# The recurrence's eight rounds in pairs around the four output quarters, in a fused attention, recurrence and mixture-of-experts layer

## The chip, the cores and the metric

The kernel runs on one core of one Trainium2 chip. The metric is the device time of one execution in microseconds (us), as the median of several runs of the same program. One more execution was recorded by the hardware profiler; all rows shown here come from it. TensorE (PE in the profile, with its weight loads as PEld) does the matrix products and the transposes, VectorE (DVE) and ScalarE (ACT) the element-wise work, GpSimd (POOL) and SyncE (SP) mostly issue transfers.

## What is computed

The reference is one layer of a hybrid encoder for a prompt of 1024 rows plus 16 meta rows and a sample stream of 64 rows. The part that matters here, cut to its lines:

```python
z = hn @ w_in
cq, ckv_pre, kr_pre, hq, hf, hi, hg = jnp.split(z, ...)
o_lat = attend(q_lat, q_rope, ckv, krope)                        # 8 heads, masked softmax
o_mla = jnp.einsum('bshc,chv->bshv', o_lat, w_uv).reshape(B, S, MLA_WIDTH)
o_hg, s_new = _hgrn2(hq, hf, hi, hg, lb, hg_gnorm, s0)           # 4 heads, gated recurrence
h = h + jnp.concatenate([o_mla, o_hg], axis=-1) @ w_o
h = h + _hier_moe(_rmsnorm(h, ffn_norm), ...)
# in _gated_scan, per block:
attn = jnp.einsum('bthk,bshk,btshk->bhts', qb, kb, decay)        # pairs of tokens within a block
S_new = jnp.exp(bL)[..., None] * S + jnp.einsum('bshk,bshv->bhkv', kb * jnp.exp(bL[:, None] - b), vb)
```

The kernel computes the recurrence's token-to-token weights without exponentials of sums: it builds them over doubling distances (1, 2, 4, ... 64 tokens), one distance a round.

## The kernel before

The rows are cut into nine tiles of up to 128 rows: first the short tile (64 sample rows and 16 meta rows), then the eight prompt tiles, here called tile 0 to tile 7. The kernel has an input phase, an attention phase and an expert phase, each closed by a barrier of all engines. Only the attention phase, about 276 us to 816 us of the profiled execution, has to do with the change.

One list, `STEPS`, sets the order of that phase. Every engine walks the same list in order and does its share of each step (ScalarE walks a copy, `STEPS_ACT`, in which the softmax of heads 2 to 7 stands behind the next transposes). Nothing is reordered at run time; an engine whose next instruction must wait keeps all that stands behind it waiting. For the tile at place `i` of the order the list mixes three tiles' work:

- for tile `i` itself, eight heads. `score` (TensorE L1062: one to two products of 512 columns or fewer), then on VectorE a small memset of the mask, a maximum (L1274, L1275) and the negated maximum (L1277), then on ScalarE the exponentials (L882 for the row, L888 for the 16 meta columns). Two heads later `attn`: TensorE transposes the probabilities (L915), ScalarE (L640) or VectorE (L687) copies them to SBUF, and TensorE multiplies them by the values (L933), with the products one group behind the transposes.
- for tile `i - 1`, the output projection in four quarters: `wot` in head 1 (eight transposes L915; ScalarE writes the high parts, L649; VectorE the low parts, L652), and `wo` in heads 2, 3, 5 and 7 (12 products of 512 columns: L1103, L1104, L1107; VectorE adds the result to the residual, L1288). The weights of a quarter are brought anew from DRAM by GpSimd (L784, L785) when the quarter before the last is done.
- for tile `i + 1`, the recurrence: eight rounds `h`, numbered 0 to 7. Rounds 0 and 1 are L1005 on TensorE and L1180, L1182 on VectorE (round 1 also scales keys and queries for the next distance, L1158, L1202); rounds 2 to 7 are L1011 on TensorE and L1194 (or L1192), L1158, L1202 on VectorE. All rounds write PSUM bank 7, so a round's products wait until VectorE has read the round before (`s_b7free`), and, from round 2 on, until it has scaled keys and queries (`s_lvl`).

`score`, `wo` and a few others share two pairs of PSUM banks in turn: each waits until the step two places earlier in that list has been read. In head 6 stands `q`, the projection of the next tile's queries (L985), read by ScalarE (L869). `hf` in head 0 (VectorE L1213) finishes the recurrence's output of tile `i`.

In the kernel before, each head `hd` of the tiles at places 0 to 7 has exactly one round, `h` number `hd`, behind `score` and behind the quarter, where there is one, and ahead of `attn`. The last tile has none. `WO_AT` holds the heads of the quarters:

```python
WO_AT = [{2: 0, 3: 1, 5: 2, 7: 3}] * (NT - 1) + [{2: 0, 3: 1, 4: 2, 5: 3}]
```

Of the kernel before, what the change touches and what calls it, by code (L numbers as in the profile page):

```python
# [21 lines left out]
NT = 9  # L22
# [80 lines left out]
def hybrid_layer(nc, x_prompt, x_sample, cache_ckv, cache_krope, state_hgrn, meta_tokens, attn_norm, w_in, q_norm,  # L103
# [294 lines left out]
    def levels(c):  # L398
        return LEVELS[:6] if c == LAST else LEVELS


    def rounds(i):

        return len(levels(ORDER[i])) + 1
# [20 lines left out]
    def ahead(t):  # L425

        return 0 if t in SPLIT_META else META
# [21 lines left out]
    def wo_split(quarter, chunks):  # L449
        return [("ws", 0, 4 * quarter + c) for c in chunks]  # L450

    WO_AT = [{2: 0, 3: 1, 5: 2, 7: 3}] * (NT - 1) + [{2: 0, 3: 1, 4: 2, 5: 3}]
    KN = [(0, 512), (512, 512), (1024, T + PAST - 1024)]
    KB_OF = [range(0, 4), range(4, 8), range(8, KB)]
    STEPS = [("kb", kb, 0) for kb in KB_OF[2]] + [("hs", 0, 0)]
# [10 lines left out]
    for i in range(NT):  # L466
        if not ahead(ORDER[i]):
            STEPS.append(("meta", i, 0))
        for hd in range(MH):
            if i == 0:  # L470
                STEPS += [("kn", hd, 0), ("kn", hd, 1)]
            if i == 0 and hd == 6:
                STEPS.append(("v", hd, 0))
            STEPS.append(("score", i, hd))
            if i == 0 and hd != 6:
                STEPS.append(("v", hd, 0))
            side = ({1: "wot"} if i + 1 < NT else {1: "wot", 6: "sq", 7: "hn"}).get(hd)
            if hd == 0:
                STEPS.append(("hf", i, 0))
            if i and side:  # L480
                STEPS.append((side, i - 1, 0))
            if i and hd in WO_AT[i]:
                STEPS.append(("wo", i - 1, WO_AT[i][hd]))
            if hd == 6 and i + 1 < NT:
                STEPS.append(("q", i + 1, 0))
            if i + 1 < NT and hd < rounds(i + 1):
                STEPS.append(("h", i + 1, hd))
            if hd >= 2:
                STEPS.append(("attn", i, hd - 2))
            if i == 0:  # L490
                STEPS += wo_split(hd // 2, range(hd % 2 * 2, hd % 2 * 2 + 2))
        STEPS.append(("attn", i, 6))
        if 0 < i < NT - 1:
            STEPS.append(("sq", i - 1, 0))
        STEPS.append(("attn", i, 7))
        if 0 < i < NT - 1:
            STEPS.append(("hn", i - 1, 0))
        if i:
            STEPS.append(("hnt", i - 1, 0))
        if i + 1 < NT:  # L500
            STEPS.append(("hk", i + 1, 0))
        STEPS.append(("mpv", i, 0))
        if i + 1 < NT:
            STEPS.append(("ho", i + 1, 0))
        STEPS.append(("mpw", i, 0))
        if i + 1 < NT:
            STEPS.append(("qt", i + 1, 0))
            if i + 2 < NT:
                STEPS.append(("hs", i + 2, 0))
        if i:  # L510
            STEPS.append(("rt", i - 1, 0))
# [20 lines left out]
    for st in STEPS:  # L532
        kind, i, hd = st
# [1752 lines left out]
```

## Time and profile before

| | before |
|---|---|
| median of 3 runs | 1212.54 us (1211.82 to 1216.86) |
| profiled execution, its own time | 1210.7 us |
| span in the profile | 1208.8 us |
| TensorE busy | 1069.8 us (88%) |
| VectorE busy | 698.1 us (58%) |
| ScalarE busy | 524.3 us (43%) |
| GpSimd busy | 344.7 us (29%) |
| attention phase of prompt tiles 0 to 6 | about 369 us to 740 us |

The profiled execution's own time is 1.9 us more than its span and 1.8 us under the median of the runs. In the rows, "[0.65 <-ACT arena L888]" behind an instruction says that its engine sat idle 0.65 us before it, and whose work was taken to have released it. The product times overlap, so the distance from one group's start to the next one's start is a truer cost on TensorE than the duration.

### The profile page before, as it was taken

Reading aid. Unit: us, or ns where it says so; the run is one execution under the profiler, and the core shown is the slowest. Engines: PE = TensorE matmul, PEld = TensorE weight load, DVE = VectorE, ACT = ScalarE, POOL = GpSimd, SP = SyncE. Lnnn points to the kernel's source line nnn. Section 1 sums busy time; section 2 is a strip of 40 time slices with the busy share of each in tenths; the row PEclk is TensorE's granted clock in tenths of the full one; section 3 lists DMA queues with packets and bytes.
Section 4 is the critical chain, followed back from the end, with each engine's and each line's share of the span. In section 5 each row is a group of like instructions: output and inputs, shape, how many; then the busy total and the mean of one; then the engine's idle time right before and its main releaser. Section 6 shows DMA issues by size and latency. Waiting matters only on the chain.

```text
span 1208.8 us, 18220 instructions
## 1 busy us (share of the span) xinstructions
PE 1069.8 (88%) x5777; PEld 861.7 (71%) x5777; DVE 698.1 (58%) x1326; ACT 524.3 (43%) x1025; POOL 344.7 (29%) x368
## 2 busy tenths in 40 slices
PE   5999999998887888999999999983999999999950
PEld 4889889975455777777778777772777777877840
DVE  4330610127665667566565655438777787777867
ACT  4432421213432323223233333312777788888823
POOL 3100510000641111111111111201556565656655
PEclk9999999999998899999999999996999999999985
DMA  8340141131669577564655543844889877877667
GB/s 276 111 162 1 44 144 51 45 103 35 224 220 367 207 255 257 203 243 144 222 198 189 189 144 132 301 182 145 278 298 319 281 262 259 283 244 256 252 235 277
DMA packets 105764, 242.83 MB, mean 201 GB/s; under 512 B 15248, under 2 KB 63840, under 8 KB 95456
## 3 DMA queue, kind: packets, MB, share of 16 engines
q0 software_dynamic: 23328, 122.17, 28.5%
q1 hardware_dynamic: 81312, 117.42, 28.5%
q10 hardware_dynamic: 1056, 2.36, 0.6%
q8 instruction: 39, 0.64, 0.2%
q14 instruction: 29, 0.24, 0.1%
HBM read 243.31 MB, written 48.94 MB: 242 GB/s over the span
## 4 chain that ended last, share of the span: by engine, by line
PE 57%; DMA 12%; DVE 10%; issue 8%; ACT 6%; SPq 5%; POOL 2%; POOLq 0%; DVEq 0%; ACTq 0%
DMA below<-in_w 8%; PE ps L1062 4%; PE ps L2176 4%; PE ps L2178 4%; PE ps L2177 4%; PE ps L915 4%; PE ps L933 3%; PE ps L1011 3%; PE ps L1103 3%; SPq L1413 3%; PE ps L1104 3%; PE ps L1107 3%; PE ps L2171 3%; PE ps L2170 3%; PE ps L2172 3%
## 5 line engine op out<-in xcount | busy, mean ns | idle before, releaser
L1829 DVE TENSOR_TENSOR low<-below,high 128x1024 fp32r<-128x1024 f32 x128 | 156.2, 1257 | 35.7 <-ACT high L1526 35.7
L1625 PE MATMUL ps<-high 128*128 128x512 f32 x384 | 156.0, 406 | 10.7 <-DVE low L1839 7.1
L1501 POOL TENSOR_TENSOR low<-below,high 128x1024 fp32r<-128x1024 f32 x62 | 129.0, 2081 | 94.5 <-ACT high L1546 93.5
L1627 PE MATMUL ps<-high,low 128*128 128x512 f32 x384 | 150.7, 392 | 0.0
L1626 PE MATMUL ps<-low,high 128*128 128x512 f32 x384 | 150.3, 391 | 0.0
L1526 ACT ACTIVATE high<-below 128x1024 fp32r<-128x1024 f32 x128 | 130.1, 1069 | 38.7 <-DMA below<-in_w 38.5
L640 ACT ACTIVATE arena<-ps 128x512 f32<-128x512 f32 (+8 forms) x100 | 50.0, 510 | 178.3 <-PE ps L915 177.9
L784 POOL DMA_DIRECT2D high<-wo_dram x34 | 18.7, 551 | 287.5 <-PE ps L1107 276.9
L915 PE MATMUL ps<-arena 128*128 128x128 f32 (+4 forms) x613 | 93.8, 275 | 7.3 <-ACT arena L640 2.2
L1625 PEld LDWEIGHTS ps<-high 128*128 128x128 f32 x384 | 72.5, 189 | 27.8 <-issue 11.3
L933 PE MATMUL ps<-arena 128*128 128x64 f32 (+2 forms) x624 | 83.4, 269 | 6.3 <-DVE arena L687 2.7
L1062 PE MATMUL ps<-arena 96*128 96x512 f32 (+3 forms) x192 | 79.2, 523 | 10.7 <-ACT arena L888 6.5
L915 PEld LDWEIGHTS ps<-arena 128*128 128x128 f32 (+4 forms) x613 | 70.8, 148 | 24.3 <-issue 16.9
L2176 PE MATMUL ps<-high 128*128 128x512 f32 (+3 forms) x216 | 84.0, 389 | 3.1 <-DVE low L2218 3.1
L933 PEld LDWEIGHTS ps<-arena 128*128 128x128 f32 (+2 forms) x624 | 77.6, 190 | 10.6 <-DVE arena L687 3.9
L1627 PEld LDWEIGHTS ps<-high,low 128*128 128x128 f32 x384 | 72.4, 188 | 16.0
L882 ACT ACTIVATE arena<-ps,arena 80x320 f32<-80x320 f32 (+8 forms) x72 | 51.3, 713 | 74.4 <-DVE arena L1277 45.2
L2178 PE MATMUL ps<-high,low 128*128 128x512 f32 (+3 forms) x216 | 82.8, 383 | 0.0
L2028 POOL TENSOR_SCALAR arena<-arena 128x1 f32<-128x1 f32 (+7 forms) x33 | 10.6, 320 | 252.7 <-ACT arena L864 95.4
L2177 PE MATMUL ps<-low,high 128*128 128x512 f32 (+3 forms) x216 | 82.6, 382 | 0.0
L1626 PEld LDWEIGHTS ps<-low,high 128*128 128x128 f32 x384 | 72.7, 189 | 13.2
L1546 ACT ACTIVATE high<-below 128x1024 fp32r<-128x1024 f32 x64 | 67.7, 1060 | 23.3 <-DMA below<-in_w 23.3
(251 smaller groups left out, 2219.0 us busy)
## 6 DMA issues: line engine op xcount, KB each, us to landing
below<-in_w SPq DMA_DIRECT2D x256, 256.0 KB
high<-wo_dram POOLq DMA_DIRECT2D x36, 1024.0 KB, 5.9
low<-wo_dram POOLq DMA_DIRECT2D x36, 1024.0 KB, 8.2
below<-in_w POOLq DMA_DIRECT2D x64, 512.0 KB
y_dram<-arena SPq DMA_DIRECT2D x32, 512.0 KB, 4.7
arena<-in_x_prompt SPq DMA_DIRECT2D x15, 512.0 KB
below<-in_w_in SPq DMA_DIRECT2D x14, 512.0 KB, 7.6
out<-arena SPq DMA_DIRECT2D x9, 512.0 KB, 2.7
```

The source lines that it names most:

```text
L915: ins = pe.transpose(ps[0:width, 4 + g % 2, n * P:n * P + rows], src, ident[0:rows, 0:rows])
L933: ins = pe.matmul(ps[0:R, 6, hd * VD:(hd + 1) * VD], p_t[0:w, ip % 2, n, 0:R], v_rows[0:w, kb, hd * VD:(hd + 1) * VD], start=hd == 0 and g ...
L1062: ins = pe.matmul(ps[0:R, bank + n // 512, 0:m], q_t[0:QD, hd, 0:R], k_t[0:QD, hd, k0 + n:k0 + n + m], start=True, stop=True)
L1501: pool.tensor_tensor(w2_lo[s % UN][:, c], w2_in[:, c], w2_hi[s % UN][:, c].bitcast(F32), ALU.subtract).then_inc(s_w2lo, 1)
L1526: act.activation(chunk(w13_hi[j], c), chunk(w13_in, c), ACT.Copy).then_inc(s_w13hi, 1)
L1625: pe.matmul(out, x_hi, w_hi, start=start, stop=False)
L1626: pe.matmul(out, x_hi, w_lo, start=False, stop=False)
L1627: return pe.matmul(out, x_lo, w_hi, start=False, stop=stop)
L1829: dve.tensor_tensor(chunk(w13_lo[j], c), chunk(w13_in, c), chunk(w13_hi[j], c).bitcast(F32), ALU.subtract).then_inc(s_w13lo, 1)
L2176: pe.matmul(out, x_hi[:, kc, toks], wh[:, kc, 0:nn], start=kc == 0, stop=False)
L2177: pe.matmul(out, x_hi[:, kc, toks], wl[:, kc, 0:nn], start=False, stop=False)
L2178: ins = pe.matmul(out, x_lo[:, kc, toks], wh[:, kc, 0:nn], start=False, stop=kc == KC - 1)
```

## The change

In tiles 0 to 6 (places 1 to 7) the rounds of the next tile's recurrence no longer stand one in each head. The head of quarter `p` has round `2p` ahead of the quarter and round `2p + 1` behind it; heads 0, 1, 4 and 6 have no round. The quarters stay in heads 2, 3, 5 and 7. Place 0, in which there is no quarter, keeps one round in each head, and the last tile has no rounds. No instruction is added or removed; since five lines are added, every later line has a number five higher.

```diff
             if i and hd in WO_AT[i]:
-                STEPS.append(("wo", i - 1, WO_AT[i][hd]))
+                part = WO_AT[i][hd]
+                if i + 1 < NT:
+                    STEPS.append(("h", i + 1, 2 * part))
+                STEPS.append(("wo", i - 1, part))
+                if i + 1 < NT:
+                    STEPS.append(("h", i + 1, 2 * part + 1))
             if hd == 6 and i + 1 < NT:
                 STEPS.append(("q", i + 1, 0))
-            if i + 1 < NT and hd < rounds(i + 1):
+            if i == 0 and hd < rounds(i + 1):
                 STEPS.append(("h", i + 1, hd))
```

TensorE at the start of tile 4, heads 0 to 2, before: score (two products), round 0 (L1005), score, the eight transposes of `wot`, round 1, score, and the first product of quarter 0.

```order
L1062 MATMUL ps<-arena 128x512
L1062 MATMUL ps<-arena 128x144
L1005 MATMUL ps<-arena 128x256 x2
L1062 MATMUL ps<-arena 128x512
L1062 MATMUL ps<-arena 128x144
L915 MATMUL ps<-arena 128x128 x8
L1005 MATMUL ps<-arena 128x256 x2
L1062 MATMUL ps<-arena 128x512
L1062 MATMUL ps<-arena 128x144
L1103 MATMUL ps<-high 128x512
```

The same place of the changed kernel (L1067 is the old L1062, L920 the old L915, L1010 the old L1005, L1108 the old L1103):

```order
L1067 MATMUL ps<-arena 128x512
L1067 MATMUL ps<-arena 128x144
L1067 MATMUL ps<-arena 128x512
L1067 MATMUL ps<-arena 128x144
L920 MATMUL ps<-arena 128x128 x8
L1067 MATMUL ps<-arena 128x512
L1067 MATMUL ps<-arena 128x144
L1010 MATMUL ps<-arena 128x256 x2
L1108 MATMUL ps<-high 128x512
```

Round 0 moved from behind the first score to behind the third, and round 1 from behind the transposes to behind quarter 0.

VectorE at the same place, before, from `hf` (L1213) to the end of round 1's first two instructions:

```order
L1213 SCALAR_TENSOR_TENSOR arena<-arena 128x128 x4
L1180 TENSOR_TENSOR arena<-ps,arena 128x256
L1182 COPY_PREDICATED arena<-arena,ps 128x128
L1274 MEMSET ps 64x64
L1275 TENSOR_REDUCE arena<-ps 128x1
L1277 TENSOR_SCALAR arena<-arena 128x1
L652 TENSOR_TENSOR low<-ps,high 128x512 x2
L1180 TENSOR_TENSOR arena<-ps,arena 128x256
L1182 COPY_PREDICATED arena<-arena,ps 128x128
```

And in the changed kernel (L1218 is `hf`, L1279 to L1282 the maximum, L657 the low parts, L1185 and L1187 a round, L1293 the residual's addition of quarter 0):

```order
L1218 SCALAR_TENSOR_TENSOR arena<-arena 128x128 x4
L1279 MEMSET ps 64x64
L1280 TENSOR_REDUCE arena<-ps 128x1
L1282 TENSOR_SCALAR arena<-arena 128x1
L657 TENSOR_TENSOR low<-ps,high 128x512 x2
L1279 MEMSET ps 64x64
L1280 TENSOR_REDUCE arena<-ps 128x1
L1282 TENSOR_SCALAR arena<-arena 128x1
L1185 TENSOR_TENSOR arena<-ps,arena 128x256
L1187 COPY_PREDICATED arena<-arena,ps 128x128
L1293 TENSOR_TENSOR arena<-arena,ps 128x512
L1185 TENSOR_TENSOR arena<-ps,arena 128x256
```

The maxima of heads 1 and 2 moved ahead of round 0, and the reading of round 0 now stands behind the low parts.

TensorE from `q` of head 6 to the start of quarter 3 in the same tile, before:

```order
L985 MATMUL ps<-arena 128x384 x4
L1011 MATMUL ps<-arena 96x64 x4
L915 MATMUL ps<-arena 128x128 x3
L933 MATMUL ps<-arena 128x64 x2
L915 MATMUL ps<-arena 128x128 x2
L933 MATMUL ps<-arena 128x64 x3
L1062 MATMUL ps<-arena 128x512
L1062 MATMUL ps<-arena 128x144
L1103 MATMUL ps<-high 128x512
```

And in the changed kernel:

```order
L990 MATMUL ps<-arena 128x384 x4
L920 MATMUL ps<-arena 128x128 x3
L938 MATMUL ps<-arena 128x64 x2
L920 MATMUL ps<-arena 128x128 x2
L938 MATMUL ps<-arena 128x64 x3
L1067 MATMUL ps<-arena 128x512
L1067 MATMUL ps<-arena 128x144
L1016 MATMUL ps<-arena 96x64 x4
```

Round 6 moved from ahead of head 6's transposes to behind head 7's score.

## Rows read from the trace of the kernel before

**Rows 1.** Windows (stretch, length, busy per engine, clock, DMA): tile 0, tile 5.

```profile
370.00:410.00 40.00, 32.25 (x178) 24.10 (x179) 24.12 (x81) 9.97 (x43) 6.39 (x13) 0.91 0.89 313
617.00:676.00 59.00, 56.77 (x365) 46.40 (x365) 37.16 (x94) 19.62 (x57) 7.13 (x13) 1.00 0.54 188
```

**Rows 2.** TensorE's waits, 370 to 810 us: total us, times, longest.

```profile
PE ps L1062 <- ACT arena L888: 6.5, 9, 1.4
PE ps L1103 <- ACT arena L888: 4.4, 8, 0.7
PE ps L1005 <- DVE arena L1182: 3.5, 7, 1.4
...
PE ps L1103 <- DMA low<-wo_dram: 1.2, 1, 1.2
```

**Rows 3.** Timeline, start of tile 4 (start us, duration us, engine, line).

```profile
561.65 1.35 PE L1062 MATMUL ps<-arena 96*128 96x512 f32 x4
...
562.84 1.03 PE L1005 MATMUL ps<-arena 128*128 128x256 f32 x4
...
564.19 1.14 DVE L1213 SCALAR_TENSOR_TENSOR arena<-arena 128x128 f32<-128x128 f32 x4
...
564.81 1.04 PE L915 MATMUL ps<-arena 128*128 128x128 f32 x8
...
565.24 0.20 ACT L888 ACTIVATION_READ_ACCUMULATOR arena<-ps,arena 128x1 f32 x1
565.25 0.42 DVE L1180 TENSOR_TENSOR arena<-ps,arena 128x256 f32<-128x256 f32 x1
...
566.14 0.11 DVE L1274 MEMSET ps<- 64x64 f32 x1
...
566.19 1.13 PE L1005 MATMUL ps<-arena 128*128 128x256 f32 x4 [0.34 <-DVE arena L1182]
566.28 0.84 DVE L1275 TENSOR_REDUCE arena<-ps 128x1 f32<-128x656 f32 x1
...
569.01 1.29 DVE L652 TENSOR_TENSOR low<-ps,high 128x512 fp32r<-128x512 f32 x2 [1.69 <-ACT high L649]
...
569.08 0.47 PE L1103 MATMUL ps<-high 128*128 128x512 f32 x1 [0.65 <-ACT arena L888]
...
571.92 0.99 PE L1011 MATMUL ps<-arena 128*126 128x64 f32 x8
```

**Rows 4.** Timeline, tile 4, from the end of `q` to head 7's score.

```profile
596.06 0.81 PE L1011 MATMUL ps<-arena 128*96 128x64 f32 x8
596.26 0.81 ACT L869 ACTIVATE arena<-ps 128x768 f32<-128x768 f32 x1 [4.04 <-PE ps L985]
596.71 0.49 PE L915 MATMUL ps<-arena 128*128 128x128 f32 x3
...
597.25 0.49 ACT L640 ACTIVATE arena<-ps 128x384 f32<-128x384 f32 x1 [0.17 <-PE ps L915]
...
598.82 1.37 PE L1062 MATMUL ps<-arena 96*128 96x512 f32 x4
```

**Rows 5.** Timeline of TensorE, start of tile 6, the widest with rounds.

```profile
681.13 1.13 PE L1005 MATMUL ps<-arena 128*128 128x256 f32 x4 [0.18 <-DVE arena L1182]
...
684.50 0.47 PE L1103 MATMUL ps<-high 128*128 128x512 f32 x1 [0.70 <-ACT arena L888]
```

**Rows 6.** Timeline of TensorE, tile 0 (head 7) and tile 1 (head 3).

```profile
399.56 0.51 PE L1062 MATMUL ps<-arena 96*128 96x144 f32 x2 [0.80 <-ACT arena L888]
...
427.36 0.72 PE L1062 MATMUL ps<-arena 96*128 96x272 f32 x2 [1.19 <-ACT arena L888]
```

**Rows 7.** Windows of 4 us in tiles 0 and 1, columns as in rows 1.

```profile
380.00:384.00 4.00, 2.61 (x9) 1.62 (x10) 1.19 (x6) 0.81 (x6) 0.00 (x0) 0.82 1.13 395
384.00:388.00 4.00, 3.86 (x20) 2.76 (x18) 1.37 (x3) 0.00 (x0) 1.07 (x2) 0.75 0.78 280
...
424.00:428.00 4.00, 2.81 (x18) 2.22 (x18) 3.81 (x12) 1.09 (x5) 1.15 (x2) 1.00 0.38 96
```

## The prediction, made before the changed kernel was run

> **What bounds the kernel now.** I read the windows by tile first, then TensorE's waits over the attention phase, then the timeline at the places where the change moves work. In the windows the reader is to see that TensorE is nearly full where the change acts: in tile 5 it is busy 56.77 of 59 us, in tile 0, whose heads are short, 32.25 of 40 us [rows 1]. So a round of the recurrence costs the same wherever it stands, unless it stood where TensorE would have waited anyway. That is the whole question: which waits do the rounds fill now, and which would they fill afterwards.
>
> The list of waits gives the stakes [rows 2]. Round 1 waits for VectorE's reading of round 0 (L1005 after L1182) 3.5 us in 7 tiles. Quarter 0 waits for ScalarE's chain, most of the 4.4 us in 8 places of L1103 after L888. Scores wait for the exponentials of an earlier head, 6.5 us in 9 places. No single wait in the list is above 1.4 us. These sums are small against the 6 us that 0.5% of this kernel makes, which is about what a measurement of it can tell from no change.
>
> **What the change does not do.** It adds and removes no instruction and no transfer. The quarters stay in their heads, so the pairs of PSUM banks are taken in the same order, and ScalarE's row of work is the same. VectorE's work is the same in sum (24.12 of 40 us in tile 0, 37.16 of 59 us in tile 5) [rows 1]. GpSimd and SyncE are moved past nothing; their waits for a finished quarter, a read round 1 or a stored row only come earlier or later by what is worked out below, and the transfers behind them are used most of a tile later. The one exception is tile 0, where quarter 1 waits 1.2 us for its weights [rows 2]; I come back to it.
>
> **Part 1, heads 0 to 2, worked out in tile 4** [rows 3]. Before: the scores start at 561.65, round 0 at 562.84, the transposes at 564.81, round 1 at 566.19 after 0.34 us of waiting, quarter 0 at 569.08 after 0.65 us, round 2 at 571.92. So one score costs 1.19 us from start to start, a round 562.84 to 563.7, that is 0.87, and a quarter 2.84.
>
> Now without rounds 0 and 1 in heads 0 and 1. Head 1's score starts at 562.84 and the transposes at 562.84 + 1.10 = 563.94. Head 2's score could start at 564.9, but its banks are those of head 0's score, and ScalarE reads these until 565.24 + 0.20 = 565.44. It starts at 565.5: a new wait of 0.6 us. Round 0 follows at 566.7 and is over at 567.55.
>
> What is gained stands on VectorE. There the maximum of head 1 no longer stands behind round 0's reading, which took from 565.25 to 566.14, so it starts 0.89 us sooner. The exponentials of head 1 and, behind them, the high parts and quarter 0 (569.08) come 0.9 us sooner too: quarter 0 starts at 568.2, with a wait of 0.65 us ahead of it, as before. It ends at 571.0.
>
> What is lost again: VectorE makes the low parts (569.01 before, 568.1 now; 1.2 us), then head 2's maximum (1.1 us: in head 1 the memset stands at 566.14 and the maximum takes 0.84 from 566.28, with 0.13 for the negated maximum), and only then reads round 0 (0.89 us): 568.1 + 1.2 + 1.1 + 0.9 = 571.3. Round 1 must wait for that, since both use bank 7. TensorE stands ready at 571.0, so round 1 starts at 571.35 and ends at 572.2. Before, round 2 ended at 571.92 + 0.83 = 572.75. So head 0's probabilities are transposed 0.5 us sooner, but round 2 is still to come (0.83 us); it follows head 3's score, which kept its distance from the transposes. Balance at quarter 1: 0.83 - 0.45 = **0.4 us later**.
>
> In tile 6 the same chain, with a maximum and exponentials over 912 columns, starts from waits of 0.18 and 0.70 us [rows 5]. There is less wait to save at round 1, and the longer maximum of head 2 holds round 0's reading longer: I take 0.6 us lost there, 0.5 in tile 5. In tiles 1 to 3 the score after head 2 waits long for the exponentials (1.19 us in tile 1 [rows 6]) whatever stands ahead, and that wait moves along; round 2 now follows a shorter score. I take 0, 0 and 0.2 us.
>
> **Part 2, heads 4 and 6.** Head 4's round now stands behind head 5's score, ahead of quarter 2, in the same head as the quarter. Nothing waits between in the wide tiles; in tile 2, head 4's products have to wait for a copy that round 3's reading delays on VectorE, 0.25 us. In tiles 0 and 1 it goes the other way: without head 4's round TensorE transposes head 2's probabilities sooner, and head 4's exponentials, for which quarter 2 waits, come about 0.35 us sooner.
>
> Head 6 costs in all tiles [rows 4]. In tile 4, `q` ends at 596.06. Round 6 took 0.65 us from there, the transposes came at 596.71, and ScalarE, busy with reading `q` (596.26 + 0.81), copied them from 597.25 on; the exponentials and head 7's score (598.82) hang on that copy. Without round 6 the transposes start at 596.06, but ScalarE is free only at 597.03: the copy moves up by 0.2 us, not by 0.65, and so does the score. Round 6 then follows the score, in full. Loss: 0.65 - 0.2 = **0.45 us**. In tiles 3 and 6 the group has four transposes, the copy can move up by 0.33, and the loss is 0.3. In tile 0 the copy already followed the reading of `q` at once, and head 7's score waits 0.80 us [rows 6]: loss 0.65.
>
> **Part 3, heads 3, 5 and 7.** Here a round's reading is hidden: VectorE has 2.84 us of products, 569.08 to 571.92 [rows 3], for the first round's reading and scaling (1.5 to 2 us), and the round behind the quarter stood there before. I cost this at nothing; if that cover failed, the second round would wait some tenths.
>
> **Tile 0** is apart. Whatever is won or lost in heads 0 to 2 ends in the wait of quarter 1 for its weights, issued before the tile: 0. After it, head 4 without a round lets the exponentials that quarter 2 waits for come 0.4 us sooner, and head 6 costs 0.65: 0.25 us later.
>
> **The sum.** Tiles 0 to 6: 0.25 + 0.2 + 0.7 + 0.5 + 0.85 + 0.95 + 0.95 = 4.4 us (tile 1: head 6's 0.55 less 0.35 at head 4; tile 2: 0.25 + 0.45; tile 3: 0.2 + 0.3; tile 4: 0.4 + 0.45; tile 5: 0.5 + 0.45; tile 6: 0.6 + 0.35). Nothing downstream absorbs it: the last tile and the expert phase behind the barrier start later by as much. From the profiled execution, 1210.7 us, that is 1215.1; on the median, 1212.54 + 4.4 = **1217 us**, 0.4% more.
>
> Bounds: round 1's new wait and the clipped 0.2 us at ScalarE are differences of chains of four or five instructions. If head 2's maximum did not delay round 0's reading at all, each tile start would gain 0.4 us and the sum would be about 2; if neither the copy nor the maximum moved up, each tile would lose both rounds' cost less what waits round 1 had, and the sum would be about 8.
>
> **A rule weighed.** The row: from 424 to 428 us TensorE is busy 2.81 of 4 us in short pieces and the granted clock stays at 1.00, that is 2.4 GHz; around 384 us, behind the long waits of tile 0, it is 0.75 [rows 7]. The Trainium skill's page "TensorE: Matmul & The Clock Gate", section "A second HAM failure mode: psum-queue depth-cycling", says that short idle times between groups of products, as buffers are handed round, can let the clock swing between its two levels. By that rule the change, which sets waits closer together at each tile's start, would lose clock; the trace agrees only in tile 0.
>
> **Rivals.**
> 1. *Slower by the clock.* At tiles 1 to 3 the three waits ahead of score 2, quarter 0 and score 3 (0.75, 1.0 and 1.2 us in tile 1, by the working above with its shorter rows) fall within 8 us without a filler, and the clock falls to 1.2 GHz as it does at 380 to 388 us, where the two windows at 0.82 and 0.75 lost 0.7 + 1.0 = 1.7 us [rows 7]. [...] Three tiles give 5 us on top: 1222. Against it: in sum over each start, TensorE waits about as long as before. 12%.
> 2. *Faster.* The 3.5 us of round 1's waits go [rows 2], and round 0's reading off head 1's path is kept, because the two new waits (score 2 and round 1) are shorter than I have them, and head 6's score follows the transposes by a fixed distance. Then 7 tiles gain 0.4 to 0.5 us each: 1209. For it: the moved round is hidden by a quarter, the longest cover there is. Against it: a nearly full TensorE had few waits to fill, and heads 0, 1, 4 and 6 lose their filler. 16%.
> 3. *It doesn't act.* The order shown above differs in every one of the seven tiles, so this is excluded but for the case that all differences vanish in the tile's own slack: 1212.5. 5%.
>
> My forecast has the remaining 67%, with its own range 1214 to 1221. Two in ten are to be left out, so the range is 1209.5 to 1222.5. Slower by over 0.5% (above 1218.6): a third of the forecast's own case, 0.67 x 0.3, and most of rival 1: 0.3. Faster by over 0.5% (under 1206.5): a quarter of rival 2: 0.05. Within 0.5%: 0.65.
>
> **What would show it.** In the changed kernel: score 2 of each tile waiting about 0.6 us for ScalarE; quarter 0's wait unchanged but 0.9 us sooner; round 1 (L1010) waiting for L1187 about 0.3 to 0.6 us in tiles 4 to 6 and hardly in tiles 1 and 2; from `q`'s end to head 7's score 2.5 us in tile 4 against 2.76; round 6 behind it. Tile 4 about 0.9 us longer, the expert phase unchanged. I am wrong if round 1 never waits, if the wait behind `q` shrinks by a whole round, or if the granted clock falls at places where it was 1.00.

## The result: slower by half a per cent, and the profile after

| | before | changed |
|---|---|---|
| median of 20 runs each | 1215.38 us (1209.03 to 1217.99) | 1220.53 us (1215.72 to 1228.65) |
| ratio to before, 95% interval | | 1.0053 (1.0037 to 1.0069) |
| profiled execution, span | 1208.8 us | 1217.3 us |

The ratio makes 6.4 us (4.5 to 8.4) of 1215 us. (The two medians lie 5.15 us or 0.42% apart, the two means 6.3 us or 0.52%; I use the ratio.) The forecast was 4.4 us, with a range that reached from 1209.5 to 1222.5 us. The sign and the range were right, and the places in the main; the size was too small by a third, and the result lies on the line between "no change" and "slower" that the prediction drew, where it gave 0.65 to the one and 0.3 to the other.

The two spans differ by more than the runs do, 8.5 us, and not all of it is the change's. So I go by the tiles. As the length of a tile I take the time from the first product of the router (20 columns, L1120 before, L1125 after) that closes the tile before to the one that closes it; for tile 0 it starts with its first score. In brackets stands the granted clock, where it was not 1.00:

| tile | 0 | 1 | 2 | 3 | 4 | 5 | 6 | 7 |
|---|---|---|---|---|---|---|---|---|
| before, us | 45.83 (0.89) | 44.34 | 47.74 | 52.61 | 55.73 | 58.51 | 62.80 | 58.10 (0.97) |
| before, second trace | 42.11 | 44.40 | 47.75 | 54.74 (0.94) | 55.73 | 58.55 | 62.75 | 59.21 (0.94) |
| changed | 41.67 | 45.02 | 48.68 | 53.61 (0.97) | 56.92 | 59.80 | 64.09 | 59.50 (0.94) |
| changed less before at full clock | -0.44 | +0.68 | +0.94 | +1.0 (changed at 0.97) | +1.19 | +1.29 | +1.29 | |
| forecast | +0.25 | +0.2 | +0.7 | +0.5 | +0.85 | +0.95 | +0.95 | 0 |

The tiles that ran at full clock repeat to 0.06 us between the two traces of the kernel before. Tiles 1, 2, 4, 5 and 6, at full clock in all three traces, are 5.4 us longer together. With tile 0, compared at full clock, and tile 3, which had a fall of the clock in the changed kernel whose share in the 1.0 us I can't separate, it is about 6.0 us over tiles 0 to 6. Tile 7, whose order is unchanged, differs by where the clock fell, and so does tile 0 between the two traces of the kernel before. Of the rest of the 8.5 us, the stretch behind tile 7 took 19.87 us at a clock of 0.83 in the changed kernel and 17.03 at 1.00 in the first trace of the kernel before; what follows it took 2.3 us more, and 2.5 us more in the second trace of the kernel before.

Over the whole execution the busy times look unchanged. Part 1 of the page of the changed kernel:

```profile
PE 1070.4 (88%) x5777; PEld 861.2 (71%) x5777; DVE 697.9 (57%) x1326; ACT 526.0 (43%) x1025; POOL 346.0 (28%) x368
```

But the first trace of the kernel before ran its tile 0 at a lower clock, with 4.6 us more of busy time, and this hides a rise elsewhere. Tile 6, before and changed (columns as in [rows 1]):

```profile
674.19:736.99 62.80, 60.66 (x385) 48.55 (x384) 37.78 (x94) 21.32 (x59) 6.63 (x12) 1.00 0.48 168
674.87:738.96 64.09, 61.34 (x386) 48.59 (x385) 37.61 (x94) 21.38 (x59) 6.64 (x12) 1.00 0.47 165
```

TensorE is busy 0.68 us longer here with the same work. In the five tiles at full clock together it has 1607 products in both kernels, and of the 5.4 us by which they are longer 3.0 us are idle time and 2.4 us are busy time (the profile models the ends of products, so the split is rough). So waiting is only a part of the loss; the same products also cost more by where they stand. The rows of tile 4 below show two such cases.

TensorE's waits in the changed kernel from 370 to 816 us (total us, times, longest), to be held against [rows 2]; every line number is five higher:

```profile
PE ps L1067 <- ACT arena L893: 11.7, 18, 1.4
PE ps L938 <- DVE arena L692: 4.7, 6, 1.2
...
PE ps L1108 <- ACT arena L893: 2.0, 3, 0.8
...
PE ps L1108 <- ACT high L654: 1.5, 1, 1.5
...
PE ps L1010 <- DVE arena L1187: 1.2, 3, 0.5
```

Scores now wait 11.7 us in 18 places for exponentials, where it was 6.5 us in 9; that is the wait that took the fillers' place. Quarter 0's wait for the exponentials went from 4.4 us in 8 places to 2.0 in 3 (one of 1.5 us in tile 0 now counts for the high parts, L654). Round 1 waits 1.2 us in 3 tiles, where it was 3.5 us in 7. The wait of a product with the values (L938) for a copy by VectorE grew from 2.7 us (L933) to 4.7 us.

The start of tile 4 in the changed kernel's timeline, against [rows 3]:

```profile
559.85 2.45 PE L1067 MATMUL ps<-arena 96*128 96x512 f32 x8
...
562.14 1.04 PE L920 MATMUL ps<-arena 128*128 128x128 f32 x8
...
563.44 0.20 ACT L893 ACTIVATION_READ_ACCUMULATOR arena<-ps,arena 128x1 f32 x1
563.53 0.11 DVE L1279 MEMSET ps<- 64x64 f32 x1
...
563.70 1.37 PE L1067 MATMUL ps<-arena 96*128 96x512 f32 x4 [0.51 <-ACT arena L893]
...
564.90 1.03 PE L1010 MATMUL ps<-arena 128*128 128x256 f32 x4
...
566.41 1.29 DVE L657 TENSOR_TENSOR low<-ps,high 128x512 fp32r<-128x512 f32 x2 [1.70 <-ACT high L654]
566.47 0.47 PE L1108 MATMUL ps<-high 128*128 128x512 f32 x1 [0.54 <-ACT arena L893]
...
569.24 0.44 DVE L1187 COPY_PREDICATED arena<-arena,ps 128x128 f32<-128x128 int32 x1
...
569.74 1.13 PE L1010 MATMUL ps<-arena 128*128 128x256 f32 x4 [0.28 <-DVE arena L1187]
570.71 0.71 PE L920 MATMUL ps<-arena 128*128 128x128 f32 x5
...
572.81 1.37 PE L1067 MATMUL ps<-arena 96*128 96x512 f32 x4 [0.15 <-ACT arena L893]
574.02 0.99 PE L1016 MATMUL ps<-arena 128*126 128x64 f32 x8
...
574.82 0.48 PE L1108 MATMUL ps<-high 128*128 128x512 f32 x1
```

Head 3's score and quarter 1 of the same tile in the kernel before:

```profile
574.85 1.37 PE L1062 MATMUL ps<-arena 96*128 96x512 f32 x4 [0.15 <-ACT arena L888]
575.96 0.49 PE L1103 MATMUL ps<-high 128*128 128x512 f32 x1
```

The reader is to see the two waits that the prediction announced, 0.51 us ahead of head 2's score and 0.28 us ahead of round 1, and to count from the first score (559.85, before 561.65). Quarter 0 starts at 6.62 (before 7.43, 0.81 sooner), head 0's transposes at 10.86 (before 571.92 + 0.83, that is 11.10; 0.24 sooner), and quarter 1 at 14.97, behind round 2, where it was at 14.31: 0.66 us lost. The two cases of a higher cost by place: round 1 behind its wait takes 570.71 - 569.74 = 0.97 us to the start of the transposes, and 0.86 us without a wait (571.45 to 572.31 in the run with round 0 ahead of the transposes, below); and head 3's score takes 574.02 - 572.81 = 1.21 us ahead of a round, and took 575.96 - 574.85 = 1.11 us straight ahead of a quarter.

And from the end of `q` to quarter 3 of the same tile, against [rows 4]; first TensorE, then ScalarE:

```profile
595.01 0.49 PE L920 MATMUL ps<-arena 128*128 128x128 f32 x3
...
597.49 1.37 PE L1067 MATMUL ps<-arena 96*128 96x512 f32 x4 [0.15 <-ACT arena L893]
598.70 0.82 PE L1016 MATMUL ps<-arena 128*96 128x64 f32 x8
599.32 0.47 PE L1108 MATMUL ps<-high 128*128 128x512 f32 x1
```

```profile
595.21 0.81 ACT L874 ACTIVATE arena<-ps 128x768 f32<-128x768 f32 x1 [4.04 <-PE ps L990]
595.92 0.49 ACT L645 ACTIVATE arena<-ps 128x384 f32<-128x384 f32 x1
```

From `q`'s end to head 7's score it is 597.49 - 595.01 = 2.48 us (before 2.76). ScalarE copies the transposed probabilities at 595.92, back to back with its reading of `q`: the transposes came 0.65 us sooner, the copy only 0.28. Here too the score ahead of a round takes 598.70 - 597.49 = 1.21 us.

### The profile page after: what moved, and what is told of

Same layout as the page of the kernel before. It is cut to its first block, busy times and chain, and to the rows that moved or that the text cites. A ratio compares the mean times of both kernels' runs of the same rounds, so it can differ in the third digit from the quotient of the medians.

```text
span 1217.3 us, 18219 instructions
## 1 busy us (share of the span) xinstructions
PE 1070.4 (88%) x5777; PEld 861.2 (71%) x5777; DVE 697.9 (57%) x1326; ACT 526.0 (43%) x1025; POOL 346.0 (28%) x368
## 4 chain that ended last, share of the span: by engine, by line
PE 56%; DMA 12%; DVE 10%; issue 8%; ACT 7%; SPq 4%; POOL 2%; POOLq 0%; ACTq 0%; DVEq 0%
DMA below<-in_w 8%; PE ps L1067 5%; PE ps L2181 4%; PE ps L2183 4%; PE ps L2182 4%; PE ps L920 4%; PE ps L938 3%; PE ps L1016 3%; PE ps L1108 3%; PE ps L2176 3%; PE ps L2175 3%; PE ps L2177 3%; SPq L1418 3%; PE ps L1109 2%; PE ps L1112 2%
## 5 line engine op out<-in xcount | busy, mean ns | idle before, releaser
L920 PE MATMUL ps<-arena 128*128 128x128 f32 (+4 forms) x613 | 94.9, 278 | 7.8 <-ACT arena L645 2.2
L1067 PE MATMUL ps<-arena 96*128 96x512 f32 (+3 forms) x192 | 80.5, 535 | 15.8 <-ACT arena L893 11.7
L920 PEld LDWEIGHTS ps<-arena 128*128 128x128 f32 (+4 forms) x613 | 72.7, 148 | 29.1 <-issue 19.8
L938 PE MATMUL ps<-arena 128*128 128x64 f32 (+2 forms) x624 | 83.3, 269 | 8.8 <-DVE arena L692 4.7
L2033 POOL TENSOR_SCALAR arena<-arena 128x1 f32<-128x1 f32 (+7 forms) x33 | 15.3, 464 | 253.9 <-ACT arena L869 93.1
L938 PEld LDWEIGHTS ps<-arena 128*128 128x128 f32 (+2 forms) x624 | 76.9, 189 | 14.5 <-DVE arena L692 6.8
```

The source lines that it names most:

```text
L920: ins = pe.transpose(ps[0:width, 4 + g % 2, n * P:n * P + rows], src, ident[0:rows, 0:rows])
L938: ins = pe.matmul(ps[0:R, 6, hd * VD:(hd + 1) * VD], p_t[0:w, ip % 2, n, 0:R], v_rows[0:w, kb, hd * VD:(hd + 1) * VD], start=hd == 0 and g ...
L1067: ins = pe.matmul(ps[0:R, bank + n // 512, 0:m], q_t[0:QD, hd, 0:R], k_t[0:QD, hd, k0 + n:k0 + n + m], start=True, stop=True)
```

## The experiments

Each kernel is the kernel before with another placing of the rounds in tiles 0 to 6. In the diffs, `AHEAD` and `BEHIND` say by head which rounds stand ahead of the quarter and which behind it; the loop reads

```diff
+            if i and i + 1 < NT:
+                STEPS += [("h", i + 1, n) for n in AHEAD.get(hd, ())]
             if i and hd in WO_AT[i]:
                 STEPS.append(("wo", i - 1, WO_AT[i][hd]))
...
-            if i + 1 < NT and hd < rounds(i + 1):
-                STEPS.append(("h", i + 1, hd))
+            if i + 1 < NT:
+                STEPS += [("h", i + 1, n) for n in (BEHIND.get(hd, ()) if i else range(hd, hd + 1))]
```

My theory was that the loss sits at two places, the start of the tile and head 6. The first four runs take the change apart.

**The start alone: rounds 0 to 3 in pairs.**

```diff
+    AHEAD = {2: (0,), 3: (2,)}
+    BEHIND = {2: (1,), 3: (3,), 4: (4,), 5: (5,), 6: (6,), 7: (7,)}
```

> Rounds 0 to 3 stand in pairs around quarters 0 and 1, rounds 4 to 7 one in each head as before. Theory: the new waits for head 0's exponentials and for the reading of round 0 give back what VectorE wins, tile 4 takes 55.73 + 0.66 = 56.4 us, tiles 0 to 6 together 3 to 4 us more, 1.003 of before, and with the excess of the runs that move round 6 and round 4 alone it adds up to the changed kernel's 56.92 us. Rival (the loss is head 6 alone): 55.8 us.

Tile 4 took 56.38 us, 0.65 us more. The ratio was 1.0011 (0.9988 to 1.0034), which can't tell 0.3% from nothing; the tiles can.

**The third pair alone: round 4.**

```diff
+    AHEAD = {5: (4,)}
+    BEHIND = {0: (0,), 1: (1,), 2: (2,), 3: (3,), 5: (5,), 6: (6,), 7: (7,)}
```

> Only round 4 moves, from head 4 to head 5 ahead of quarter 2; all else as before. Theory (nothing waited there in the wide tiles): tile 4 takes 55.73 + 0.1 us, the kernel is 1.0005 of before, and tiles 0 and 1 may gain a few tenths. Rival (each pair costs the same): 56.0 us, 1.0013.

Tile 4 took 55.82 us, 0.09 us more; ratio 1.0012 (0.9994 to 1.0029). The gain of a few tenths in tile 1 did not come (44.29 us against 44.34 and 44.40).

**The last pair alone: round 6.**

```diff
+    AHEAD = {7: (6,)}
+    BEHIND = {0: (0,), 1: (1,), 2: (2,), 3: (3,), 4: (4,), 5: (5,), 7: (7,)}
```

> Only round 6 moves, from head 6 to head 7 ahead of quarter 3; all else as before. Theory (ScalarE, busy with reading q, holds the copy of head 6's transposes, so head 7's score comes 0.28 us sooner only and round 6 is paid in full behind it): tile 4 takes 55.73 + 0.45 = 56.2 us, tiles 0 to 6 together 3 us more, 1.0025 of before. Rival (each pair costs the same, a quarter of tile 4's 1.19 us): 56.0 us. Rival (round 6 is free in head 7): 55.73 us.

Tile 4 took 56.16 us, 0.43 us more; ratio 1.0022 (0.9999 to 1.0044). The three excesses, 0.65 + 0.09 + 0.43 = 1.17 us, make up the changed kernel's 1.19 us. In the five tiles at full clock, against the first trace of the kernel before, with the prediction's terms in brackets:

| tile | 1 | 2 | 4 | 5 | 6 |
|---|---|---|---|---|---|
| rounds 0 to 3 | +0.37 (0) | +0.38 (0) | +0.65 (0.4) | +0.76 (0.5) | +0.85 (0.6) |
| round 4 | -0.05 (-0.35) | +0.07 (0.25) | +0.09 (0) | +0.10 (0) | +0.04 (0) |
| round 6 | +0.55 (0.55) | +0.45 (0.45) | +0.43 (0.45) | +0.44 (0.45) | +0.30 (0.35) |
| the three together | 0.87 | 0.90 | 1.17 | 1.30 | 1.19 |
| changed kernel | 0.68 | 0.94 | 1.19 | 1.29 | 1.29 |

They add up to 0.1 us but for tile 1. A pair does not cost the same wherever it stands, so the rivals with an equal share fall.

**Rounds 0 and 1 back in heads 0 and 1, the other pairs kept.**

```diff
+    AHEAD = {3: (2,), 5: (4,), 7: (6,)}
+    BEHIND = {0: (0,), 1: (1,), 3: (3,), 5: (5,), 7: (7,)}
```

> Rounds 0 and 1 go back into heads 0 and 1; rounds 2/3, 4/5 and 6/7 stay in pairs around quarters 1, 2 and 3. Theory (the loss comes from round 2 leaving head 2's place behind quarter 0, and from round 6 leaving head 6): the start of a tile is no better than in the changed kernel, tile 4 takes 55.73 + about 1.2 us, the kernel is 1.005 of before. Rival (the loss is that rounds 0 and 1 left heads 0 and 1): tile 4 loses only the 0.45 us of head 6, 56.2 us, and the kernel is 1.003 of before.

The kernel took 1.0071 (1.005 to 1.0091) of before, tile 4 56.81 us. Putting rounds 0 and 1 back where they were brings only 0.11 us of 1.19. Less what rounds 4 and 6 cost alone, round 2's move costs 1.08 - 0.09 - 0.43 = 0.56 us by itself. What is lost at the start is the filler of head 2, behind quarter 0. The rows show it, in that run's timeline, VectorE, ScalarE and TensorE in turn:

```profile
574.54 0.15 DVE L1281 TENSOR_SCALAR arena<-arena 128x1 f32<-128x1 f32 x1
```

```profile
574.73 0.79 ACT L886 ACTIVATE arena<-ps,arena 128x640 f32<-128x640 f32 x1 [0.38 <-DVE arena L1281]
```

```profile
575.92 1.37 PE L1066 MATMUL ps<-arena 96*128 96x512 f32 x4 [0.64 <-ACT arena L892]
```

VectorE's row (low parts, reading and scaling of round 1, maximum of head 2) ends at 574.54 + 0.15 and releases head 2's exponentials, and head 3's score waits 0.64 us for these. Without round 2 ahead of it TensorE comes to this wait sooner, not through it, and round 2 is paid in full later. The runs of this kernel are longer than the 1.005 that was expected, though the interval just reaches it; in its trace the clock also fell in tile 5 (62.90 us at 0.95), to which I come back.

The next three runs go at the start of the tile itself.

**Round 0 of the changed kernel ahead of the transposes.**

```diff
             if hd == 0:
                 STEPS.append(("hf", i, 0))
+            if i and i + 1 < NT:
+                STEPS += [("h", i + 1, n) for n in FIRST.get(hd, ())]
             if i and side:
...
+    FIRST = {1: (0,)}
+    AHEAD = {3: (2,), 5: (4,), 7: (6,)}
+    BEHIND = {2: (1,), 3: (3,), 5: (5,), 7: (7,)}
```

> The changed kernel, but round 0 stands in head 1 between the score and the transposes; its reading on VectorE then falls ahead of the low parts, where VectorE waits 1.7 us for ScalarE. Theory (round 1's wait and the wait for head 0's exponentials both come from where round 0 stands): the waits of 0.5 us ahead of head 2's score and of 0.3 to 0.5 us ahead of round 1 go, the wait ahead of quarter 0 grows to 1.2 us or so, tile 4 takes 56.92 - 0.4 = 56.5 us, 1.0035 of before. Rival (round 1 waits for its own product group, not for that reading): 56.9 us.

Tile 4 took 56.38 us (0.54 less than the changed kernel, where 0.4 was expected), the kernel 1.0011 (0.999 to 1.0032) of before, less than the 1.0035 that was expected. TensorE in that run's timeline:

```profile
566.02 1.27 PE L1069 MATMUL ps<-arena 96*128 96x512 f32 x4
568.61 0.47 PE L1110 MATMUL ps<-high 128*128 128x512 f32 x1 [1.32 <-ACT arena L895]
```

Head 2's score (566.02) no longer waits, nor does round 1, and the wait ahead of quarter 0 has grown to 1.32 us. So this wait is the hard one: the quarter hangs on ScalarE, and ScalarE on head 1's maximum on VectorE.

**The finish of the recurrence's output later, rounds as in the kernel before.** `hf`, 1.14 us of VectorE [rows 3], stands between the maxima of heads 0 and 1, and nobody needs it until the next tile's transposes.

```diff
-            if hd == 0:
+            if hd == (3 if i else 0):
                 STEPS.append(("hf", i, 0))
```

> The rounds stand as before, one in each head; only the finish of the recurrence's output (hf, four VectorE instructions, 1.14 us) moves from head 0 to head 3 in places 1 to 8. Theory (each tile starts on VectorE's chain: maximum of head 0, hf, reading of round 0, maximum of head 1, then ScalarE's exponentials and high parts, then quarter 0): quarter 0 starts 1.1 us sooner, round 1 no longer waits, and hf falls into VectorE's idle time ahead of quarter 1's addition. Tile 4 takes 55.73 - 1.0 = 54.7 us, the kernel is 0.994 to 0.996 of before. Rival (the tile's start is bound by the 0.5 us waits for banks, and hf in head 3 delays that head's chain): tile 4 at 55.5 us or more, 0.999.

The median was 1206.51 us, 0.9946 (0.9924 to 0.9968) of before, and tile 4 took 54.69 us. This kernel beats both. VectorE and TensorE at the start of tile 4 in it:

```profile
565.41 0.11 DVE L1281 MEMSET ps<- 64x64 f32 x1
```

```profile
561.98 1.35 PE L1069 MATMUL ps<-arena 96*128 96x512 f32 x4
...
566.01 1.03 PE L1012 MATMUL ps<-arena 128*128 128x256 f32 x4
566.88 1.27 PE L1069 MATMUL ps<-arena 96*128 96x512 f32 x4
568.34 0.47 PE L1110 MATMUL ps<-high 128*128 128x512 f32 x1 [0.20 <-issue]
```

Head 1's maximum starts at 565.41, 3.43 us behind the first score (before 566.14 - 561.65 = 4.49). Round 1 (566.01) has no wait, and quarter 0 starts at 6.36 instead of 7.43 with 0.20 us of waiting.

**The same with the pairs.** The changed kernel with `hf` in head 3.

> The changed kernel with hf in head 3 as well. Theory: quarter 0 is ready 1.1 us sooner, but TensorE must still wait about 0.5 us ahead of head 2's score, so only 0.7 us comes through there, and round 1's wait goes too: tile 4 takes 56.92 - 1.1 = 55.8 us, the kernel is about 1.000 of before and slower than the run with the rounds one in each head by 0.4 to 0.5%. Rival (the pairs lose only because VectorE is late at the start): tile 4 at 54.9 us, level with that run.

The ratio was 1.0007 (0.9984 to 1.0031); tile 4 took 56.17 us, 1.48 us more than with the rounds one in each head, where I had expected 55.8. Head 2's score still waits 0.51 us. The part that I had missed is in VectorE's row of head 3, in this run's timeline:

```profile
578.29 1.14 DVE L1220 SCALAR_TENSOR_TENSOR arena<-arena 128x128 f32<-128x128 f32 x4
...
580.90 0.69 DVE L1295 TENSOR_TENSOR arena<-arena,ps 128x512 f32<-128x512 f32 x1
```

```profile
579.67 1.08 PE L1114 MATMUL ps<-high,low 128*128 128x512 f32 x4
580.81 1.05 PE L1018 MATMUL ps<-arena 128*124 128x64 f32 x8
```

`hf` (578.29), the reading of round 2 and its scaling now end only just ahead of the quarter's addition at 580.90, past the end of the quarter's products (579.67 + 1.08). Round 3 starts 580.81 - 579.67 = 1.14 us behind the start of the quarter's last group, where it is 0.91 us in the run with the rounds one in each head, and takes 0.07 us longer: 0.3 of the 0.37 us that I had missed. Attaching a second round to a quarter uses up VectorE's free time there, which one round and `hf` fit into.

**A second trace of the kernel before.**

> The kernel before in its own order, written with the tables of the other runs; a second trace of it. If the clock falls at tiles 0, 3 and 7 have to do with the run and not with the order, this trace has another set of them, and tiles 1, 2, 4, 5 and 6, which were at full clock, repeat to 0.1 us (44.34, 47.74, 55.73, 58.51, 62.80).

It stands in the table of the tiles: tiles 1, 2, 4, 5 and 6 within 0.06 us, and the clock fell in tiles 3 and 7 instead of 0 and 7.

## Why the prediction was right, and where it was too small

**What bounds the kernel: right. That a round costs the same wherever it stands: not quite.** No instruction is added, but of the 5.4 us in the five tiles at full clock only 3.0 us are waiting; 2.4 us are busy time of the same products in other places. The prediction counted waits and fixed costs of a round and a score. And the waits that it called small against 6 us had one sum of 6.5 us among them, the one that grew.

**Part 1, the start: right in its mechanism, too small.** Both new waits came (0.6 forecast and 0.51 measured; 0.35 and 0.28), VectorE's gain ahead of quarter 0 came as 0.81 instead of 0.9 us. The balance was 0.66 us and not 0.4. In tile 4 two terms were mis-sized. The step "so head 0's probabilities are transposed 0.5 us sooner" gave 0.24: round 1 started at 9.89 behind the first score, not at 571.35 - 561.65 = 9.70, and took 0.97 us, as round 1 behind its wait had done in the kernel before (566.19 [rows 3] to the next score at 567.16), while I had reckoned with 0.85. And the round between a score and a quarter costs more than its own 0.80 us: from score to round it is 574.02 - 572.81 = 1.21 us, where the score straight ahead of a quarter had taken 1.11.

**Part 1 in the narrow tiles: missed.** "I take 0, 0 and 0.2 us" was wrong in tiles 1 and 2, with 0.37 and 0.38 us for the first four rounds alone. In tile 1 of the changed kernel quarter 1 comes 11.71 us behind the first score (411.96) instead of 11.35 (416.37 to 427.72). TensorE there, before and changed:

```profile
422.12 0.47 PE L1103 MATMUL ps<-high 128*128 128x512 f32 x1 [0.57 <-ACT arena L888]
...
427.72 0.60 PE L1103 MATMUL ps<-high 128*128 128x512 f32 x1
```

```profile
416.90 0.47 PE L1108 MATMUL ps<-high 128*128 128x512 f32 x1 [0.79 <-ACT arena L893]
...
422.31 0.72 PE L1067 MATMUL ps<-arena 96*128 96x272 f32 x2 [1.19 <-ACT arena L893]
...
423.67 0.47 PE L1108 MATMUL ps<-high 128*128 128x512 f32 x1
```

Quarter 0 comes 0.81 us sooner, as in tile 4, and head 3's score waits its 1.19 us in both kernels, as the prediction said. But from this score to quarter 1 it is now 423.67 - 422.31 = 1.36 us, with round 2 between, and was 427.72 - 427.36 = 0.36 us [rows 6], and round 1 behind quarter 0 takes 0.17 us more than round 2 did. So the step that failed is the price of the moved round: 1.17 us and not the 0.8 us that the gain would have covered. A wait that I had not looked for is not on this path: with round 0 gone, head 1's score waits 0.22 us for VectorE to read the router's last result, but quarter 0, which then waits 0.79 us, is no later for it.

**Part 2, heads 4 and 6: right for head 6, wrong for head 4 in the narrow tiles.** Head 6 was forecast at 0.45 us in tile 4, 0.3 by the working and 0.35 in the sum in tile 6, and cost 0.43 and 0.30 alone. That tile 4 came out so close has some luck in it: the copy moved up by 0.28 us and not 0.2, and the score ahead of the round took 0.10 us more. Head 4 was to cost 0.25 us in tile 2 and cost 0.07; it was to gain 0.35 us in tiles 0 and 1. In tile 1 the product with head 1's probabilities (L938) waits 0.65 us for VectorE, and the three tenths are gone:

```profile
429.51 0.66 PE L938 MATMUL ps<-arena 128*128 128x64 f32 x4 [0.65 <-DVE arena L692]
```

**Part 3, the cover by a quarter's products (2.84 us): right** in the changed kernel, in which no round behind a quarter after the first waits. That the cover is thin showed only when `hf` was added to it.

**Tile 0: wrong at its start, right behind it.** The changed kernel's tile 0 is 0.44 us shorter than the second trace's, where I had forecast 0.25 longer. The step that failed is that the wait of quarter 1 for its weights takes up whatever the start does. In the changed kernel quarter 1 does not wait for weights and starts 381.10 - 369.17 = 11.93 us behind the first score; in the second trace of the kernel before it starts at 381.75 - 369.12 = 12.63, behind 1.23 us of waiting for them. From quarter 1 on the changed kernel is 0.26 us longer, as forecast. Why the weights were there sooner stays open; I can't separate order from transfers.

**The sum: 4.4 us forecast, about 6.0 by the tiles and 6.4 (4.5 to 8.4) by the runs.** Tiles 1 to 6 are each 0.2 to 0.5 us longer than forecast, 2.2 us together, and tile 0 is 0.7 us shorter. Most of it is the mis-sized start of the tile.

**The rivals.** *Slower by the clock* named tiles 1 to 3. In the trace of the changed kernel tiles 1 and 2 ran at 1.00. In tile 3, and in the stretch behind tile 7, the clock fell where it had been 1.00 in the first trace of the kernel before, which was one of the signs of being wrong; but it fell at both places in that kernel's second trace too, and in tile 3 it fell at 508 us, ahead of the tile's waits. The mean clock of the 20 runs of the changed kernel is 0.959, against 0.960 and 0.959 for the kernel before in the two later series; 0.001 of 1216 us is about 1 us, an estimate of what the clock can have in the 6.4 us. The rival is not dead for pairs of rounds in general: in two other traces with such pairs the clock did fall at the start of a tile behind waits, as the last section shows. The rule of the Trainium skill's page "TensorE: Matmul & The Clock Gate", section "A second HAM failure mode: psum-queue depth-cycling", that short idle times as buffers are handed round let the clock swing, did not show in the changed kernel's tile 1, which had waits of 0.79 and 1.19 us at 1.00; those two traces agree with it. *Faster* fell: round 1's 3.5 us went down to 1.2 us, as it said, but this bought nothing. *It doesn't act* fell with the tiles.

**The likeliest class.** 1217 us was within 0.5% of before, and the measured 0.53% is not, by a hair; the interval, 0.37 to 0.69%, lies on both sides of that line. The chances of 0.65 and 0.3 leaned to the wrong side because of the terms above.

## What to carry to other kernels

On an engine that is nearly full, independent filler work is worth most where that engine would otherwise wait. Here spreading it over the heads beat collecting it beside the longest piece of work, which needs no filler. Count for each place what will be late next when the filler is gone (a bank, a copy on the engine that reads it), since the two ends of a moved step don't cancel: in tile 4 the first two pairs cost 0.65 us, round 4 0.09 and round 6 0.43. And hold the busy time of a stage beside its idle time, at the same clock: nearly half of the loss here shows as busy time of the same instructions. And look for work that nobody awaits inside the chain that is awaited: moving four VectorE instructions out from between two maxima gave 0.5%, as much as the reordering of eight rounds took.

## What the runs showed of the hardware that I had not expected

The clock fell not only behind waits but also where TensorE was full. From 508 to 512 us of the second trace of the kernel before, at the start of tile 3, TensorE is busy throughout, and the granted clock is at its lower level, 1.2 GHz:

```profile
504.00:508.00 4.00, 4.00 (x29) 4.00 (x29) 1.50 (x5) 0.24 (x1) 1.41 (x2) 0.74 0.04 14
508.00:512.00 4.00, 4.00 (x7) 2.25 (x8) 2.57 (x10) 0.78 (x2) 0.00 (x0) 0.50 0.00 0
```

What it did just before were products of 20 and 16 columns, the router's and those for the meta columns, in the same trace:

```profile
504.75 0.49 PE L1124 MATMUL ps<-arena 128*128 128x20 f32 x3
505.08 2.83 PE L1002 MATMUL ps<-arena 96*128 96x16 f32 x16
507.75 2.05 PE L1066 MATMUL ps<-arena 96*128 96x512 f32 x2
```

Only tiles 3 and 7 have the products of 16 columns at their start. In tile 3 the clock fell in six and in tile 7 in seven of the ten traces of one kernel or another, and in tile 0 in six. Tile 3 took 52.61 us in the first trace of the kernel before, at full clock behind the same narrow products, and 54.74 in the second. Whether these products have a part in it was not tried.

The falls behind waits touch the prediction's rival. Two traces of kernels with pairs of rounds show it, each at a place where the clock was 1.00 in all the other traces: tile 2 of the changed kernel with `hf` in head 3, and tile 5 of the kernel with rounds 0 and 1 back in their heads.

```profile
468.00:472.00 4.00, 2.63 (x13) 1.80 (x11) 3.36 (x10) 1.31 (x5) 1.15 (x2) 1.00 0.28 37
472.00:476.00 4.00, 3.97 (x15) 3.22 (x16) 2.97 (x11) 0.93 (x4) 0.00 (x0) 0.68 1.07 426
```

```profile
630.00:634.00 4.00, 2.83 (x17) 2.13 (x16) 3.16 (x8) 1.74 (x5) 1.15 (x2) 1.00 0.48 116
634.00:638.00 4.00, 4.00 (x15) 3.24 (x14) 2.09 (x5) 0.00 (x0) 0.00 (x0) 0.58 1.05 407
```

In both, the first window holds the wait for exponentials ahead of head 3's score. Tile 5 took 62.90 us there, 3.1 us more than in the changed kernel. The kernel with rounds 0 to 3 in pairs, the changed kernel and the one with round 0 ahead of the transposes did not lose the clock at these places, so two traces don't show that the order does it. In none of the ten traces did tiles 1, 4 and 6 leave 1.00, in spite of waits of over 1 us in tile 1. Which executions are hit changes from one to the next with the same order: the two traces of the kernel before differ by 3.0 us in span, with falls in other tiles. That is why this study goes by tiles at full clock.
